# ScalarE's order in the stick-breaking steps: an item's weights directly behind the next item's exponential

## The diff under test

The logarithm of an item becomes a function of its own, `stick_log1`, and stands behind the weights of the item before it. ScalarE's order in a step was Abs, Exp, Ln of item p+1, then the weights of item p; it becomes Abs, Exp of item p+1, the weights of item p, then Ln of item p+1. No instruction of another engine is touched.

```diff
@@ -1383,6 +1383,9 @@
                     e = S[r, cc]
                     last = nc.scalar.activation(e, e, ACT.Exp, scale=-1.0)
                 link(last)
+
+            def stick_log1(p_):
+                S = se[p_ % 4]
                 for r, cc in stick_parts(HEADS[p_]):
                     e = S[r, cc]
                     last = nc.scalar.activation(e, e, ACT.Ln, bias=par[r, P_EPS + 1:P_EPS + 2])
@@ -1398,10 +1401,13 @@
                 last.then_inc(sb_w, 1)
 
             stick_ln(0)
+            stick_log1(0)
             for p_ in range(LAST + 1):
                 if p_ + 1 <= LAST:
                     stick_ln(p_ + 1)
                 stick_w(p_)
+                if p_ + 1 <= LAST:
+                    stick_log1(p_ + 1)
                 if p_ == 0:
                     act.wait_ge(prod_done[1], c1 + 12)
                     act.dma_start(kc_t[:], ins["kc"]).then_inc(cache_loaded, 16)
```

## The computation

```python
def stick_breaking(q, k, v, q_pos, k_pos):
    z = jnp.einsum('bqhd,bkhd->bhqk', q, k).astype(F32) * (q.shape[-1] ** -0.5)
    mask = k_pos[None, :] < q_pos[:, None]
    log_1mb = jnp.where(mask, jax.nn.log_sigmoid(-z), 0.0)
    later = lax.cumsum(log_1mb, axis=3, reverse=True) - log_1mb
    w = jnp.where(mask, jnp.exp(jax.nn.log_sigmoid(z) + later), 0.0)
    return jnp.einsum('bhqk,bkhd->bqhd', w, v.astype(F32))
```

## The kernel as it stood

| | |
|---|---|
| median of three runs | 2207.95 us |
| profiled execution, its time | 2209.01 us |
| profiled execution, its span | 2207.2 us |
| TensorE matmul busy | 2173.8 us (98%) |
| VectorE busy | 1039.6 us (47%) |
| ScalarE busy | 364.6 us (17%) |
| GpSimd busy | 1180.0 us (53%) |
| ScalarE's Exp of the weights, first and last start | 593.1 and 677.0 us |

### Its profile

The page is one execution under the profiler, slowest core; times in us unless marked ns, Lnnn a source line. Parts: engine busy times, 40 slices in busy tenths (PEclk is TensorE's granted clock), DMA queues, the critical chain, the costliest instruction groups (busy, mean ns, idle before and its releaser), DMA issues.

```text
span 2207.2 us, 41079 instructions
## 1 busy us (share of the span) xinstructions
PE 2173.8 (98%) x17503; PEld 2134.5 (97%) x17503; DVE 1039.6 (47%) x1119; ACT 364.6 (17%) x543; POOL 1180.0 (53%) x646
## 2 busy tenths in 40 slices
PE   9999999999999999999999999999999999999998
PEld 8999999999889999999999999999998899999997
DVE  5440445524856542244654314454876664413433
ACT  3100001121474110000121000011322431100001
POOL 5665556553315555566556655655532266655563
PEclk9999999999999999999999999999999999999999
DMA  4221222222112222122232212222211222222231
GB/s 176 95 98 64 95 80 101 79 97 77 54 44 84 76 102 93 67 90 102 79 114 95 105 57 95 91 90 100 77 47 45 84 96 94 92 86 81 79 109 53
DMA packets 31465, 190.02 MB, mean 86 GB/s; under 512 B 3872, under 2 KB 6432, under 8 KB 12832
## 3 DMA queue, kind: packets, MB, share of 16 engines
q1 hardware_dynamic: 23904, 173.15, 22.1%
q10 hardware_dynamic: 7488, 15.82, 2.0%
HBM read 181.46 MB, written 7.50 MB: 86 GB/s over the span
## 4 chain that ended last, share of the span: by engine, by line
PE 91%; DVE 4%; ACT 2%; issue 1%; DMA 1%; POOL 0%; ACTq 0%; SPq 0%; DVEq 0%; POOLq 0%
PE ps L441 77%; PE ps L454 7%; DVE cacc L1985 1%; PE ps L500 1%; PE ps L1112 1%; PE ps L1158 0%; PE ps L775 0%; PE ps L701 0%; PE ps L1138 0%; DMA bt<-in_bias 0%; PE ps L1074 0%; DVE cacc L1983 0%; PE ps L1042 0%; DVE rsq L1791 0%; PE ps L857 0%
## 5 line engine op out<-in xcount | busy, mean ns | idle before, releaser
L441 PE MATMUL ps<-u,wh 128*128 128x272 f32 x6400 | 1068.9, 289 | 4.4 <-POOL wl L413 2.9
L441 PEld LDWEIGHTS ps<-u,wh 128*128 128x128 f32 x6400 | 905.5, 188 | 6.8 <-POOL wl L413 3.3
L411 POOL TENSOR_SCALAR wh<-wraw 128x1024 fp32r<-128x1024 f32 (+2 forms) x320 | 348.0, 1087 | 969.6 <-PE ps L441 719.9
L413 POOL TENSOR_TENSOR wl<-wraw,wh 128x1024 fp32r<-128x1024 f32 (+2 forms) x320 | 829.8, 2593 | 26.7
L441 PE MATMUL ps<-u,wl 128*128 128x272 f32 x3200 | 660.8, 288 | 0.0
L441 PE MATMUL ps<-a,wh 128*128 128x272 f32 x3028 | 504.5, 288 | 0.0
L441 PEld LDWEIGHTS ps<-u,wl 128*128 128x128 f32 x3200 | 500.3, 188 | 0.0
L441 PEld LDWEIGHTS ps<-a,wh 128*128 128x128 f32 x3028 | 428.4, 188 | 0.3 <-issue 0.3
L1619 DVE TENSOR_TENSOR tg<-ps,rstd 128x544 f32<-128x544 f32 x190 | 137.5, 724 | 589.2 <-PE ps L441 584.2
L441 PE MATMUL ps<-a,wl 128*128 128x272 f32 x1514 | 312.8, 288 | 0.0
L1275 ACT ACTIVATE sil<-tg 128x544 f32<-128x544 f32 x88 | 58.0, 660 | 1163.0 <-DVE tg L1619 1163.0
(11 more groups left out here) (287 smaller groups left out, 1257.8 us busy)
## 6 DMA issues: line engine op xcount, KB each, us to landing
wraw<-in_wf_in SPq DMA_DIRECT2D x87, 1024.0 KB, 4.8
wraw<-in_wf_out SPq DMA_DIRECT2D x32, 1408.0 KB, 6.0
wraw<-in_w_ab SPq DMA_DIRECT2D x12, 1024.0 KB, 4.8
wraw<-in_w_cd SPq DMA_DIRECT2D x10, 1024.0 KB, 4.8
wraw<-in_w_abo SPq DMA_DIRECT2D x8, 512.0 KB, 3.4
wraw<-in_w_cdo SPq DMA_DIRECT2D x8, 512.0 KB, 3.4
out_y<-yout ACTq DMA_DIRECT2D x16, 136.0 KB, 1.9
bt<-in_bias ACTq DMA_DIRECT2D x1, 2048.0 KB, 8.0
```

The costliest lines, as they stand in the source:

```text
L411: nc.gpsimd.tensor_scalar(wh[:, s, to], raw, 1.0, 1.0, ALU.mult, ALU.mult).then_inc(w_high, 1)
L413: nc.gpsimd.tensor_tensor(wl[:, s, to], raw, wh[:, s, to].bitcast(F32), ALU.subtract).then_inc(w_split[s], 1)
L441: last = nc.tensor.matmul(bank(b0 + 2 * s + half, 0, HT), w[:, s, k * P:(k + 1) * P], act_t[:, k0 + k, part, half * HT:(half + 1) * HT], s ...
```

## On the chip

The edit cost 0.6% of the run time.

The changed kernel takes 2220.22 us (median of 6 runs, 2218.91 to 2222.75) against 2207.52 us (6 runs of the kernel before in the same series): a ratio of 1.006, 95% interval 1.0049 to 1.0071. It is 12.7 us slower. The profiled execution took 2219.35 us, with a span of 2217.6 us.

A forecast was written before the change was run, and what follows sets the result against it. The prediction took the chain through ScalarE at 577 to 681 us as the bound: full steps lose 6 to 9 us, the sample item returns some, the last pays in full, about +6.5 us, giving 2214.5 us, range 2209.5 to 2219.

The forecast's parts named there:

- Only about 5.2 us can be given back: 577 to 681 us: TensorE idled three times for weights ahead of scores, 5.2 us in all, about what earlier weights return.
- A new loop closes, 10.7 us and somewhat more, because VectorE has no slack: Weights, Ln, VectorE's softplus and split, TensorE's sums: 10.7 us a turn against 9.7, each full step 1 to 1.4 us longer.
- The other side of the forecast: If Ln hardly moves, TensorE's 5.2 us and some slow restarts go: about 2202 us; faster by over 0.2%: chance 0.08.
- The sample item is short and gives some of it back: The short sample item's step was to return part of the 6 to 9 us lost in full steps; no size given.
- The last item pays in full: At the last item nothing hides the late Ln, so its whole delay counts; no separate size given.
- The sum of 6.5 us: Net forecast loss, about +6.5 us, from longer full steps, the sample item, attention-output steps and the last item.
- a step of 9.7 us: Old chain step through ScalarE, from one start of scores to the end of the next weights, 599.16 to 608.89 us.
- The rival: Follow-up theory: late logarithm costs by holding up VectorE's residual add and TensorE's half products; moving the add gives 2207 to 2210.

## Review

### Why the prediction was right in kind and too small in size

**The main cause.** With the logarithm of an item placed behind the weights of the item before it, weights, logarithm, softplus, split, cumulative sums and next weights form one serial loop over three engines; an undisturbed turn took 11.3 us. In the traced executions successive weights start 10.9 to 12.1 us apart after the first step, against 9.8 to 11.2 us and 6.5 us at the last item before: all steps together grew by 13.3 us, and the kernel by 12.7 us (2220.22 against 2207.52 us). The order of a single item is enough to cost time: with the new order for the last item alone, the kernel before took 2211.09 us against 2207.66 (3.4 us, in whose trace some 1.8 us are matmuls at half speed). About 3 of the 13.3 us are TensorE's clock, told below; the rest goes with the order.

How much the length of the loop itself decides is shown less well. With the low part of the split left out, which shortens the loop, the changed kernel lost 11.5 us (2220.22 to 2208.74 us) and the kernel before 1.8 us (2207.23 to 2205.46 us), but TensorE's clock held the second one up: with the half-speed matmuls taken out, an estimate, it would be about 10 against 8 us. In the two steps that ran at full clock in all four traces, the cut took 2.7 us off the changed kernel and 1.0 us off the kernel before.

**"Only about 5.2 us can be given back": right.** The forecast took TensorE's wait for the weights ahead of new scores as the most that the change could win. That wait fell from 5.2 to 1.4 us, so 3.8 us of it went, and more was lost elsewhere: TensorE's wait for VectorE's adds alone rose from 0.9 to 10.8 us.

**"A new loop closes, 10.7 us and somewhat more, because VectorE has no slack": right.** VectorE's wait for the logarithm rose from 21.1 to 48.2 us, and the undisturbed turn of 11.3 us holds the residual add that the forecast named, 0.44 us. Leaving out the step into the sample item's weights and the last step, the growth of the other six is 1.84, 1.46, 0.70, 0.13, 0.79 and 0.84 us, together 5.8 us; the forecast had 6 to 9 us for six or seven full steps (its own 1 to 1.4 us a step make 6 to 9.8). The other side of the forecast, about 2202 us, asked that the logarithm hardly move; the longer wait for it shows that it moved.

**"The sample item is short and gives some of it back": wrong.** The step into its weights became 2.0 us longer (9.84 to 11.83 us). Its softplus is short, but its sums stand behind a half product on TensorE that waits for VectorE's add, and that add waits behind the softplus and the late logarithm; ScalarE stood idle 4.5 us ahead of these weights. Most of the 2.0 us is clock: this half product and the sums took 6.56 us, partly at half speed, where they took 4.92 us before. So the short item gave nothing back, and without the clock it would have cost about 0.4 us more than before.

**"The last item pays in full": right, but its price was mis-sized, and this is the step that failed.** The sum of 6.5 us names no price for the last item and has room only for about that of a full step, 1 to 1.4 us. It measured 5.6 us. Before, the last item's logarithm and softplus had started 2.7 and 1.3 us ahead of the weights of the item before it, so its own weights followed 6.49 us behind those. After, they start behind them, and its weights follow 12.06 us behind. Of the 5.6 us about 1.2 are clock (its sums took 3.8 instead of 2.6 us); about 4.4 us are the order. The forecast set a closed turn against a step of 9.7 us, and the last step of the old order was much shorter than that. With 5.8 and 2.0 us this makes 13.3 us in the steps.

**Not foreseen: TensorE's clock.** The forecast's sum put this term at nothing; only its other side spoke of slow restarts. In the trace after, the granted clock fell to 0.5 in three places, the lower of its two levels (1.2 instead of 2.4 GHz). The same twelve matmuls of a half product took 1.54 us in one step and 3.09 us in another behind a wait of 2.65 us, and six matmuls of the sums 1.43 and 2.50 us; the half product and sums of the sample item are the third. The kernel before had one such place (the scores of the last item, 2.31 instead of 1.31 us). On the chains these places cost about 4.4 us after and 1.4 us before, which gives the 3 us named above, an estimate from one execution of each. With idle matmuls put into the waits the clock fell at other places, for as long, and the time was 2218.74 us: that run took nothing away and so gives no price. Why it falls behind some waits and not behind others stays open.

**The rival.** TensorE's waits were named after VectorE's adds (10.8 us), which suggests that moving these adds ahead of the softplus would bring the time back. It did not (2218.71 us against 2220.22 us): the wait for the adds fell to 1.2 us and the wait for the split rose from 2.3 to 9.6 us.

### What to carry to other kernels

Before two instructions of an in-order engine are exchanged, follow the delayed one through the other engines until it comes back: if its result is needed by the next run of the instruction that now stands ahead of it, the exchange has closed a loop, and the step costs the sum of all its members. Price such a loop against each step of the old schedule by itself, the last one above all: here it was the shortest, because most of its work had been done ahead of or beside the weights before it. And a wait view names the branch that came last; when two branches start from the same late instruction, taking one away only gives the wait another name. Before two times a few us apart are compared, look at the granted clock in the stretch of both: here it hid, by estimate, most of what one cut was worth to the kernel before.

### What the runs showed of the hardware

A change of ScalarE's table cost 1.28 us with 0.01 to 0.02 us on either side (load at 609.61 behind weights that end at 609.60, logarithm at 610.91). The Trainium skill, "ScalarE: Activation LUTs", section "What ACT_TABLE_LOAD costs", gives 1283 ns for the load, which agrees, and a drain on top that makes about 2.66 us per switch; no drain of that size stands in these rows.

A table load can wait with the instruction that needs it: in the kernel before with the last item's order changed, the load for the last weights began at 677.84, when VectorE's split ended, though ScalarE had been idle for 4.33 us; the weights then waited 2.11 us more for TensorE's sums.

TensorE's half clock did not follow the length of the wait alone. Behind a wait of 2.70 us at 614.32 us the granted clock of the changed kernel stayed at 1.00 in the stretch 610 to 620 us, and behind one of 2.65 us at 671.06 us it was at 0.5. With idle matmuls added, that first wait was gone, and yet the granted clock from 610 to 620 us was 0.66. (Its busy time of 9.92 us of 10 instead of 6.82 is in part the half speed itself, with 61 matmuls against 59; but TensorE's waits from 600 to 610 us, 0.55, 1.18 and 1.38 us, were no longer than the 1.38, 1.18 and 1.38 us without them.) The Trainium skill, "TensorE: Matmul & The Clock Gate", section "What's actually happening", says that activity releases the throttle; the low clock behind some of the waits fits that, but in the stretch 610 to 620 us it was the execution with the shorter waits that had the lower clock.
